# Gate projections as a 2 by 2 block product with seven float16 products instead of one bfloat16 product

**Profiler page.** How to read it: one execution, slowest core, us unless ns; L and a number is a source line. 1 busy time by engine, 2 the same in 40 slices (tenths; PEclk the granted TensorE clock), 3 DMA queues, 4 the chain that set the end, 5 groups by cost and what they waited for, 6 DMA issues and landing times.

```text
span 2354.2 us, 47752 instructions; the slowest of 8 cores (2349.1 to 2354.2 us)
## 1 busy us (share of the span) xinstructions
PE 2284.0 (97%) x18105; PEld 1579.9 (67%) x18105; DVE 1301.1 (55%) x2330; ACT 1130.1 (48%) x1856; POOL 155.4 (7%) x360
## 2 busy tenths in 40 slices
PE   6999999999999999999999998799999999999998
PEld 2444456777777777666676665687488568748856
DVE  5745575444443443353333336787388458737855
ACT  3525675888888885121111336353045125404556
POOL 1000002000000000000000011000000000000000
PEclk9999999999999999999999999899999999999999
DMA  9523233000002003374747740344444444344453
GB/s 233 148 47 54 36 55 48 11 9 11 8 3 37 8 7 55 80 122 78 133 75 160 134 72 1 55 90 74 92 77 85 74 85 90 74 86 84 90 99 144
DMA packets 33199, 172.32 MB, mean 73 GB/s; under 512 B 3280, under 2 KB 8272, under 8 KB 19152
## 3 DMA queue, kind: packets, MB, share of 16 engines
q0 software_dynamic: 23904, 138.49, 33.1%
q1 hardware_dynamic: 9072, 30.79, 3.9%
HBM read 293.06 MB, written 8.39 MB: 128 GB/s over the span
## 4 chain that ended last, share of the span: by engine, by line
PE 92%; DVE 2%; DMA 2%; ACT 2%; issue 1%; POOL 0%; DVEq 0%; ACTq 0%; POOLq 0%
PE ps L1082 22%; PE ps L1101 13%; PE ps L896 10%; PE ps L658 8%; PE ps L810 7%; PE ps L915 5%; PE ps L903 5%; PE ps L616 4%; PE ps L782 4%; PE ps L791 2%; PE ps L793 2%; PE ps L586 2%; DMA wdva<-wflat 2%; PE ps L689 1%; PE ps L745 1%
## 5 line engine op out<-in xcount | busy, mean ns | idle before, releaser
L1299 ACT ACTIVATE pT<-ps 128x768 bf16<-128x768 f32 (+2 forms) x576 | 417.3, 741 | 67.4 <-PE ps L793 25.7
L1457 ACT ACTIVATE ubuf<-ps 128x257 f32<-128x257 f32 (+1 forms) x352 | 134.2, 383 | 483.8 <-PE ps L1082 475.4
L1101 PE MATMUL ps<-aT,wdn 128*128 128x512 bf16 (+2 forms) x1254 | 261.3, 367 | 0.0
L1082 PE MATMUL ps<-tok_lo,wup 128*128 128x257 f16 (+1 forms) x2112 | 248.7, 274 | 1.7 <-ACT ubuf L1457 1.6
L1082 PEld LDWEIGHTS ps<-tok_lo,wup 128*128 128x128 f16 x2112 | 205.8, 98 | 31.0 <-issue 2.2
L896 PE MATMUL ps<-hA,wslg 128*128 128x342 bf16 (+1 forms) x1440 | 224.2, 308 | 0.0
L1101 PEld LDWEIGHTS ps<-aT,wdn 128*128 128x128 bf16 x1254 | 120.9, 97 | 134.4
L896 PEld LDWEIGHTS ps<-hA,wslg 128*128 128x128 bf16 x1440 | 139.6, 97 | 69.4
L810 PE MATMUL ps<-dv,pT 128*128 128x129 bf16 x2048 | 182.5, 219 | 1.4 <-ACT pT L1299 1.3
L782 PE MATMUL ps<-dqm,dk 128*128 128x385 bf16 (+2 forms) x768 | 174.6, 308 | 3.6 <-ACT pT L1299 3.3
L1368 ACT ACTIVATE sg<-sg 128x342 f32<-128x342 f32 (+1 forms) x96 | 46.9, 488 | 264.2 <-DVE sg L1523 264.2
(11 more groups left out here) (300 smaller groups left out, 3795.4 us busy)
## 6 DMA issues: line engine op xcount, KB each, us to landing
wup<-wflat POOLq DMA_DIRECT2D x44, 1024.0 KB, 8.6
wslg<-wflat POOLq DMA_DIRECT2D x23, 1024.0 KB, 13.1
wdn<-wflat POOLq DMA_DIRECT2D x27, 704.0 KB, 6.3
wsl<-wflat POOLq DMA_DIRECT2D x11, 1024.0 KB, 10.0
xst<-xkv SPq DMA_DIRECT2D x10, 1024.0 KB, 6.4
wslg<-wflat POOLq DMA_DIRECT2D x15, 512.0 KB, 6.9
xst<-xkv POOLq DMA_DIRECT2D x6, 1024.0 KB, 27.9
xa<-xq SPq DMA_DIRECT2D x2, 2052.0 KB, 17.9
```

Source lines behind the costliest of these rows:

```text
L1082: m = pe.matmul(ps[:, b, 0:n], lhsT=w[:, kc * 128:(kc + 1) * 128], rhs=moving[:, kc, o:o + n], start=kc == 0 and what in ("p1", "p2", "p5" ...
L1101: m = pe.matmul(ps[:, b, 0:n], lhsT=wv[:, kc, j % 2 * 128:j % 2 * 128 + 128], rhs=aT[:, kc, c0:c0 + n], start=kc == 0, stop=kc == CPQ - 1)
L1299: act.activation(out=pT[:, u % 4, :, 0:n], in_=scores, func=AF.Exp, scale=float(64.0 ** -0.5 if kind == "d" else 192.0 ** -0.5)).then_inc( ...
L1457: act.activation(out=u_of(jj, s)[:, 1 + t0 + o:1 + t0 + o + m], in_=ps[:, chain_bank(i), 0:m], func=AF.Copy).then_inc(ACT.sem, ACT.up(what ...
```

**Old kernel.**

- measured times: 2377.31, 2421.41 (median), 2554.13 us
- the profiled execution's own time: 2356.29 us, span of its slowest core 2354.2 us
- busy share of the span: PE, DVE, ACT: 97%, 55%, 48%
- chain that ended last: PE: 92%
- granted TensorE clock in 943 to 1380 us: 1.00
- busy in 1120 to 1160 us (gate stage): PE, DVE, ACT: 40.00, 13.40, 6.10 us of 40
- PE waited for the VectorE addition to ubuf in the FFN's start: 6.5 us in 2 waits, the longest 6.3 us
- load of a 2,052 KB part of the residual (xa), from issue to landing: 17.9 us
- load of a 1,024 KB block of gate or output weights (wslg): 13.1 us

**Reference program.**

```python
z = h @ w_in                                  # h = rms_norm(x, g_mix_norm), 2048 wide
... gate_logits = last 4096 columns of z      # two branches of 2048 columns
y_a = mla_attention(...) @ w_o_mla            # 1024 -> 2048
y_b = ... @ w_o_diff                          # 1024 -> 2048
g_a, g_b = jnp.split(jax.nn.sigmoid(gate_logits), N_BRANCHES, axis=-1)
return (g_a * y_a + g_b * y_b) @ w_out
```

**Modification.** Each block's gate projection (2,048 channels to 256 columns, 1,025 tokens) is split in halves of channels, of output columns and of tokens (0 to 512, and 512 to 1024, with one token in both). It is made of seven products P1 to P7, each in two parts of 256 and 257 tokens with 8 matmuls, in float16. P1, P6, P7 and P4 go one after another into the same PSUM bank; ScalarE copies the sum so far out between them, into gb in SBUF, and VectorE adds the banks of P2, P5 and P3 there. The sigmoid then runs over 1,025 tokens at once. The token sums G1 to G4 are made once, in the last head of the attention and just behind it; the weight sums GT1 to GT4 are made by VectorE for each block during the block before. The tokens are normalised in place (hn over hA) by 16 VectorE instructions during the attention's heads 0 to 3. The branch output's matmuls stay as they are. Gate weights get two slots of their own, branch weights two of their own; the first gate weights are loaded later than before, the memory tokens and their squares earlier, and the first half of the residual (xa) at the end of the gate stage. In the FFN, the sums of pair 3 stand seven products later, and two ScalarE steps on the tokens 1.5 and 2.3 products later.

```diff
-                order += [(t + k + (jj == 1) * (6 if what == "T4" else 3), what, jj + 1, 0) for what, k in of_sums]
+                order += [(t + k + (7 * (jj == 2) + (jj == 1) * (6 if what == "T4" else 3)), what, jj + 1, 0) for what, k in of_sums]
     return [step[1:] for step in sorted(order)]
 
 
-ACT_PREP = [(12, "gain", (1, 1), 0), (13, "gain", (1, 1), 4)]
+ACT_PREP = [(13.5, "gain", (1, 1), 0), (15.3, "gain", (1, 1), 4)]
...
+        if kind == "m" and h < 4 and (g, p) in ((1, 5), (2, 1), (2, 3), (2, 5)):
+            side[u].append(("normed", h * 4 + ((1, 5), (2, 1), (2, 3), (2, 5)).index((g, p))))
+        if kind == "m" and h == 7:
+            q = {2: ("G3", 0), 3: ("G3", 1), 7: ("G1", 0), 8: ("G1", 1), 13: ("G2", 0), 14: ("G2", 1), 16: ("T", 1), 17: ("T", 2),
+                 18: ("T", 3), 19: ("T", 4)}.get(g * 8 + p)
+            if q:
+                side[u].append(("gate_sum", *q))
     side[UNITS.index(("m", 7, 0, 6))].append(("halo_sq",))
...
+GATE_ORDER = [("p1", 0), ("p2", 0), ("p5", 0), ("p6", 0), ("p1", 1), ("p7", 0), ("p2", 1), ("p5", 1), ("p4", 0), ("p6", 1), ("p3", 0),
+              ("y", 0, 0), ("p7", 1), ("y", 0, 1), ("p4", 1), ("y", 0, 2), ("p3", 1), ("y", 1, 0), ("y", 1, 1), ("y", 1, 2)]
+GATE_HELD = {("p1", 0): 10, ("p1", 1): 16.5, ("p2", 0): 3.5, ("p2", 1): 8.5, ("p5", 0): 12, ("p5", 1): 19, ("y", 0, 0): 18.6,
+             ("y", 0, 1): 19.2, ("y", 0, 2): 19.8, ("y", 1, 0): 21.1, ("y", 1, 1): 21.7, ("y", 1, 2): 22.3}
+GATE_BANK = {"p1": "p1", "p6": "p1", "p7": "p1", "p4": "p1", "p2": "p2", "p5": "p5", "p3": "p5"}
...
+    wwo = at(B + 65600, "wwo", [128, 2, 2048], BF16)
+    wg = at(B + 73792, "wg", [128, 2, 4096], F16)
+    hn = at(B, "hn", [128, KC, Q], F16)
+    gs = at(B + 131328, "gs", [128, 4, 8, HALF], F16)
+    G1, G4, G2, G3 = (gs[:, i, :, :] for i in range(4))
+    gt = at(B + 90176, "gt", [128, 3, 1024], F16)
+    gb = at(B + 164160, "gb", [128, 2, 2, Q + 3], F32)
...
+            def gate_product(what, jb, br, part):
+
+                o, n = PARTS[part]
+                (b11, b21), (t3, b22) = gate_weights(jb, br)
+                high = 512
+                loaded(("gate", jb, br))
+                pw.wait_ge(DVE.sem, DVE.at("normed", KC - 1))
+                if what in ("p5", "p6", "p7", "p4"):
+                    pw.wait_ge(DVE.sem, DVE.at({"p5": "GT1", "p6": "GT2", "p7": "GT3", "p4": "GT4"}[what], jb, br))
+                if what in ("p5", "p6", "p7", "p3"):
+                    pw.wait_ge(DVE.sem, DVE.at({"p5": "G1", "p6": "G2", "p7": "G3", "p3": "G4"}[what], part))
+                if what == "p6":
+                    pw.wait_ge(ACT.sem, ACT.at("gs1", jb, br, part))
+                if what == "p7":
+                    pw.wait_ge(ACT.sem, ACT.at("gs16", jb, br, part))
+                if what == "p4":
+                    pw.wait_ge(ACT.sem, ACT.at("gs167", jb, br, part))
+                if what == "p3":
+                    pw.wait_ge(DVE.sem, DVE.at("gc22", jb, br, part))
+                w, moving = {"p1": (b11, hn[:, 0:8, 0:513]), "p2": (b21, hn[:, 8:16, 0:513]), "p5": (gt[:, 0, :], G1),
+                             "p6": (gt[:, 1, :], G2), "p7": (t3, G3), "p4": (gt[:, 2, :], hn[:, 8:16, high:Q]), "p3": (b22, G4)}[what]
+                b = bank_of["gate", GATE_BANK[what], jb, br, part]
+                for kc in range(8):
+                    m = pe.matmul(ps[:, b, 0:n], lhsT=w[:, kc * 128:(kc + 1) * 128], rhs=moving[:, kc, o:o + n],
+                                  start=kc == 0 and what in ("p1", "p2", "p5"), stop=kc == 7, skip_group_check=True)
+                m.then_inc(MM.sem, MM.up("g" + what, jb, br, part))
+                if what == "p4":
+                    emptied[b] = (ACT, ("gc21", jb, br, part))
+                elif what == "p3":
+                    emptied[b] = (DVE, ("gc12", jb, br, part))
+                elif what == "p2":
+                    emptied[b] = (DVE, ("gc11", jb, br, part))
...
+            for i, (jb, br) in enumerate(gate_blocks()):
+                t0 = 22.5 * i
+                if (jb, br) == (2, 0):
+                    b = bank_of["n6"] = take(t0 + 3)
                     pw.wait_ge(DVE.sem, DVE.at("macc"))
                     pe.matmul(ps[:, b, 0:256], lhsT=ones[:, :], rhs=maccb[:, :], start=True,
                               stop=True).then_inc(MM.sem, MM.up("n6", "sum"))
                     emptied[b] = (ACT, ("n6", "ln"))
-                if jb > 3:
-                    memory_kv(jb - 4)
-                for br, src in enumerate((oa, ob)):
-                    wvo, wvg = weights(("wo", jb, br), 8, 256), weights(("gate", jb, br), KC, 256)
-                    loaded(("wo", jb, br))
-                    loaded(("gate", jb, br))
-                    for jl in range(2):
-                        cs = slice(jl * 128, (jl + 1) * 128)
-                        for g, (c0, n) in enumerate(QG):
-                            b = bank_of["gate", jb, br, jl, g] = turn_of(every)
-                            for kc in range(KC):
-                                m = pe.matmul(ps[:, b, 0:n], lhsT=wvg[:, kc, cs], rhs=hq[:, kc, c0:c0 + n],
-                                              start=kc == 0, stop=kc == KC - 1)
-                            m.then_inc(MM.sem, MM.up("gate", jb, br, jl, g))
-                            emptied[b] = (DVE, ("gate", jb, br, jl, g))
-                            b = bank_of["y", jb, br, jl, g] = turn_of(every)
-                            pw.wait_ge(DVE.sem, DVE.at("turned", "m", 7, g))
-                            for kc in range(8):
-                                m = pe.matmul(ps[:, b, 0:n], lhsT=wvo[:, kc, cs], rhs=src[:, kc, c0:c0 + n],
-                                              start=kc == 0, stop=kc == 7)
-                            m.then_inc(MM.sem, MM.up("y", jb, br, jl, g))
-                            emptied[b] = (DVE, ("y", jb, br, jl, g))
+                released_at_now[0] = t0
+                for h in KV_AT.get((jb, br), ()):
+                    memory_kv(h)
+                for what, *which in GATE_ORDER:
+                    if what == "y":
+                        bank_of["y", jb, br, which[0], which[1]] = take(t0 + GATE_HELD[("y", *which)])
+                        branch_out(jb, br, *which)
+                    else:
+                        if what in ("p1", "p2", "p5"):
+                            bank_of["gate", what, jb, br, which[0]] = take(t0 + GATE_HELD[what, which[0]])
+                        gate_product(what, jb, br, which[0])
...
+            def gate_copy(what, jb, br, part):
+
+                of, jl, high = {"gs1": ("p1", 0, False), "gs16": ("p6", 1, False), "gs167": ("p7", 1, True), "gc21": ("p4", 0, True)}[what]
+                d0, p0, n = gate_span(part, high)
+                if jb:
+                    aw.wait_ge(DVE.sem, DVE.at("mt", jb - 1, jl, 2))
+                aw.wait_ge(MM.sem, MM.at("g" + of, jb, br, part))
+                act.activation(out=gb[:, br, jl, d0:d0 + n], in_=ps[:, bank_of["gate", "p1", jb, br, part], p0:p0 + n],
+                               func=AF.Copy).then_inc(ACT.sem, ACT.up(what, jb, br, part))
+
+            def gate_open(jb, br, jl):
+
+                for part in range(2):
+                    if jl == 0:
+                        aw.wait_ge(DVE.sem, DVE.at("gc11", jb, br, part))
+                        aw.wait_ge(ACT.sem, ACT.at("gc21", jb, br, part))
+                    else:
+                        aw.wait_ge(DVE.sem, DVE.at("gc22", jb, br, part))
+                        aw.wait_ge(DVE.sem, DVE.at("gc12", jb, br, part))
+                act.activation(out=gb[:, br, jl, 0:Q], in_=gb[:, br, jl, 0:Q],
+                               func=AF.Sigmoid).then_inc(ACT.sem, ACT.up("gate", jb, br, jl))
+
+            for jb, br in gate_blocks():
+                if (jb, br) == (1, 0):
                     aw.wait_ge(MEM.sem, MEM.at("mem"))
                     for a in range(2):
                         if a:
                             aw.wait_ge(DVE.sem, DVE.at("msq_read", 0))
                         act.activation(out=msq[:, :, :], in_=mem32[:, 8 * a:8 * a + 8, :],
                                        func=AF.Square).then_inc(ACT.sem, ACT.up("msq", a))
...
+                for what, part in (("gs1", 0), ("gs16", 0), ("gs1", 1), ("gs167", 0), ("gc21", 0), ("gs16", 1), ("gs167", 1),
+                                   ("gc21", 1)):
+                    gate_copy(what, jb, br, part)
+                for jl in range(2):
+                    gate_open(jb, br, jl)
...
+            def normed(kc):
+
+                vw.wait_ge(MM.sem, MM.at("cq", 2, 3))
+                tt(hn[:, kc, :], hA[:, kc, :], rstd_q[:, :], ALU.mult, "normed", kc)
+
...
+                out, in0, in1, op = {"G1": (G1, hn[:, 0:8, hi], hn[:, 8:16, hi], ALU.add),
+                                     "G2": (G2, G1[:, :, lo], hn[:, 0:8, lo], ALU.subtract),
+                                     "G3": (G3, hn[:, 0:8, lo], hn[:, 0:8, hi], ALU.subtract),
```

(128 more changed lines are left out.)

91 lines of the change are left out of this document (50 added, 41 removed).

**Forecast.** TensorE was taken to bound the kernel: 27 us from columns, less 6, 3 and 2, plus 3, saves 19 us (0.8%), giving 2337 us from the profiled time or 2402 from the median; likeliest 2370, range 2334 to 2425 us.

**Effect.** The changed kernel took 2342.67 us (median of 22 runs), the kernel before 2377.32 us (median of 22 runs on the same chips). The ratio is 0.99, with a 95% interval from 0.9869 to 0.9931: about 1% faster. In some runs of either kernel one die or both show a lower granted clock and end later; the ratio leaves the slowest of them out, and those without it lie close together, 2341.3 to 2342.8 us (12 of 22) against 2354.7 to 2358.5 us (8 of 22). So 14 to 15 us is what there is to explain; the 34.7 us between the medians is more than that, because many runs of the kernel before lie near 2377 us. The cores of the profiled execution that are compared here are 0 to 3: core 3 has a span of 2338.6 us after and 2354.2 us before, 15.6 us less.

A forecast was written before the change was run, and what follows sets the result against it.

The forecast's parts named there:

- The columns, 27 us: Gate stage: 1,536 matmuls costing about 223 us become 1,792 narrower ones costing 196 us, which frees 27 us.
- VectorE and ScalarE fit in beside it: Gate stage: both engines are a third busy or less; their added copies and additions fit in each block of about 19 us.
- In the third block ScalarE's squares of the memory tokens: Third gate block: P6 must wait for ScalarE's copy, behind the memory squares and a VectorE reduction; some 6 us, once.
- Late gate weights for the second block, 2 to 3 us: Gate stage: the second block's weights are loaded only after the attention and hold up VectorE, 2 to 3 us.
- The norm's logarithm and exponential and the busier fifth block, 2 us: The norm's logarithm and exponential, and VectorE's extra work in the fifth block, cost 2 us.
- The residual arrives just in time, at no cost: Output product: the residual's first half arrives some 15 us in, which eight banks just cover.
- The FFN's later weight sums, 3 us: FFN: later weight sums may remove up to the 6.3 us wait; 3 us was counted as gain.
- The strongest way to the slower side, over 40 us: Transfers collide, output evictions start late, every block waits 2 us: over 40 us, about 2395 us; slower by over 2%: 0.08.

**Why the prediction was right, and which of its terms were off.**

The forecast was a small gain, inside 2%: 19 us by its sum, with the likeliest time put at 2370 us. Measured were 2342.67 us against 2377.32 us, ratio 0.99 with an interval from 0.9869 to 0.9931, and 14 to 15 us between the two groups of lowest times (2341.3 to 2342.8 us against 2354.7 to 2358.5 us). The direction, the class and the main mechanism held. The main cause of the gain is that TensorE, which bounds this stage, streams fewer columns: for each of the 16 gate blocks 112 matmuls of 256 or 257 columns in place of 96 of 341 or 342, 12% fewer columns at nearly the same pace (0.42 ns a column before, 0.43 ns after). The gate stage fell by 12.7 us on core 3, and with the waits that the change brought taken out again (the memory tokens' squares spread over three blocks, two blocks of key and value weights and a quarter of the residual loaded later) it fell by 25.6 us, from 349.5 to 323.9 us.

- **The columns, 27 us: right.** It was worked out from the old pace (0.145 us a matmul) and the FFN's pace for the same kind of product (0.1095 us). The new products ran at 0.110 us, a block took 19.3 us instead of 20.9 us, and 25.6 us came out.
- **VectorE and ScalarE fit in beside it: right.** VectorE's busy time in 40 us of the gate stage (1120 to 1160 us) rose from 13.4 to 18.7 us, ScalarE's from 6.1 to 11.5 us, and from 1000 us to the stage's end TensorE waited for either of them 0.3 us in all.
- **In the third block ScalarE's squares of the memory tokens, and VectorE's sums of them, hold up the copy that TensorE's next product (P6) needs before it may go on in the same bank, 6 us: the mechanism right, the size too small.** The wait was 7.7 us on core 3, and 8.8 us on cores 0 to 2. In the same stretch the granted clock went from 1.00 to 0.50, and products that take 0.88 us took about 1.7 us until it was back. On core 1 it fell some 2 us into the 8.8 us wait; on core 3 it fell just after a first wait of 2.0 us, with TensorE at work again. With the squares and sums spread over three blocks, the long wait and the low clock were gone on core 3, the gate stage was 9.2 us shorter and the kernel took 2332.8 us. What the forecast left out is the clock: it counted the idle time, and its consequence not at all. The Trainium skill gives the same two levels, in "TensorE: Matmul & The Clock Gate", Part 1: 1.2 GHz for an idle array and 2.4 GHz for a busy one. The trace agrees, with 0.50 and 1.00 of full speed.
- **Late gate weights for the second block, 2 to 3 us: the wrong block.** The second block's weights came in time: VectorE waited 0.8 us for them. The third block's took 21.8 us to land, twice the median of 10.6 us, and VectorE waited 4.1 to 6.5 us for them on cores 0 to 3. They were asked for behind the memory tokens and two blocks of key and value weights. This delayed the sums of the squares as well, so that the two causes stand in one chain. With only those key and value weights loaded two blocks later VectorE did not wait for the third block's on core 3, the wait for the copy fell to 5.2 us, the gate stage by 5.0 us, and the kernel took 2337.2 us.
- **The norm's logarithm and exponential and the busier fifth block, 2 us: did not show.** TensorE had no wait there.
- **The residual arrives just in time, at no cost: right, but the wrong transfer was watched.** VectorE could go on 11 us into the output product, and the eight banks covered that. What was late was the second block of output weights, asked for only when the last gate product was done, together with 4 MB of residual. TensorE waited 3.9 us for it on core 3, and the output product took 115.7 us instead of 111.6 us. This term stood at nothing in the sum. Its cause stays open. With the residual's second quarter held back the longest waits were still 2.8 to 3.7 us, and the kernel took the same 2340.9 us; an earlier request for the weights was not tried. By the Trainium skill, "DMA: Bandwidth & Descriptors", section "Queues, rings and completion order", each DMA engine goes round by turns between the queues that have work, a packet at a time. That fits a weight block (one queue) slowed by the residual (another queue); no run here separates it from the late request.
- **The FFN's later weight sums, 3 us: right, too small.** Together with two ScalarE steps that were also put later they gave 6.4 us when made alone in the kernel before (from 151.8 to 145.4 us between the first FFN product and the first down matmul). The 6.3 us wait disappeared, and with it a stretch at a granted clock of 0.50 behind it; a wait of 1.8 us for the tokens came in its place.
- **The strongest way to the slower side, over 40 us: did not come.** Two weight blocks and the residual did collide at the output product, for 4.1 us on core 3, but no later block waited: 0.3 us in all from 1000 us on. Its 2395 us also left out the saving; with it the same sum gives about 2377 us.

The sum by what was measured on core 3: 25.6 us from the columns, less 12.9 us in the gate stage (waits and low clock), less 4.1 us in the output product, and 6.1 us from the FFN; 0.9 us is spread elsewhere. That is 15.6 us, where the prediction had 19. The gate stage's losses were allowed for at 11 us and came to 12.9 us; the output product's 4.1 us were not in the sum; the FFN's gain was twice what was counted, and made up for most of that. That the sum came nearer than its terms is in part luck.

The one figure that was not argued from rows was the place of the median. It was put between two estimates, 2337 us (from the profiled execution) and 2402 us (from the median of three runs). The 2370 us were 27 us too high, and the lower estimate was 6 us too low: three runs that spread over 177 us said less than the profiled time did.

**What to carry to other kernels.**

When TensorE bounds a stage, a block product with fewer columns pays what its columns cost, and the pace can be taken from another stage that already runs products of that shape. What it costs beside that is order: a copy or addition that lets the next product into its bank must not stand in the queue behind work that has no hurry, nor behind anything that itself waits for a transfer, as both the squares (7.7 us) and the FFN's weight sums (6.3 us) did. Move the work that can wait into gaps, look at which later transfer is held up by each one that is asked for early, and price an idle stretch of TensorE with the clock that it loses as well. Where the slowest core counts, compare all cores of two executions and not the same core of each: a wait that is gone on one core may have moved to its neighbour.

**What the runs showed of the hardware.**

- An idle wait costs more than its length. In the third gate block TensorE waited 2.0 and 7.7 us on core 3, and the gate stage lost 12.9 us against the 323.9 us that it took with next to no waiting: of the remaining 3.2 us some 2.9 us are matmuls at half the clock, and 0.3 us were not traced. With the squares spread, core 3 had short waits of up to 1.4 us, 3.3 us in sum, and the clock stayed at 1.00.
- The length of a wait alone doesn't tell whether the clock falls. In the output product of the changed kernel core 3 waited 3.9 us and no matmul took longer than 310 ns. Core 0 waited 3.2 us for the same block, the clock went to 0.50, and its longest matmul took 493 ns. With the squares spread, a wait of 2.0 us was followed by 0.50 from 963 to 966 us on core 6, while core 5 of the same execution waited 2.1, 1.1 and 0.6 us within 8 us and stayed at 1.00. The rows are those of core 0 of the changed kernel:

```profile
  DMA wslg<-wflat: 3.2, 1
```

```profile
L988 PE MATMUL ps<-mt,wslg x768: 305/308/493, 1259.9 to 1376.2; 128*128 128x342 bf16 x128, 128*128 128x341 bf16 x64
```

- The same program ends at different times on different cores of one die. The spans of the changed kernel (the list of cores):

```profile
core 0: 2340.9 us, clock 0.992
core 1: 2332.9 us, clock 0.993
core 2: 2331.9 us, clock 0.994
core 3: 2338.6 us, clock 0.993
```

Before, cores 0 to 3 lay within 4.0 us. Cores 1 and 2 waited 4.1 and 4.5 us for the third block's gate weights and 0.6 and 0.8 us for the output weights; cores 0 and 3 waited 6.5 and 6.2 us, and 3.2 and 3.9 us. Of two neighbours (0 and 1, 2 and 3, 4 and 5, 6 and 7) one waits longer for the output weights: by 1.2 to 3.9 us in 23 of the 24 pairs of the profiled executions of the changed kernel and its five variants. Which one it is changes. The changed kernel's cores 0 to 3 ended at 2340.2, 2330.9, 2331.5 and 2340.1 us in one run and at 2330.9, 2340.5, 2340.5 and 2331.5 us in another. What makes one of two neighbours' transfers later stays open.
